# Expert blocks of 32 places on quarters of the array's columns, in a hybrid attention and mixture-of-experts trunk

## The chip, the cores and the metric

The kernel runs on one core of a Trainium2 chip. A core has five engines: TensorE (PE, matrix multiply, with its weight loads as PEld), VectorE (DVE), ScalarE (ACT), GpSimd (POOL) and SyncE (SP). Sixteen DMA engines move data between the chip's memory and the core; here SP, ACT and POOL each issue to a queue of their own (q1, q10 and q0 in the profile). The metric is the device time of one execution in microseconds.

## The reference

One decoder layer over 1024 tokens of 1024 features: RMSNorm, two gated token mixers side by side (a sliding window with sinks, and native sparse attention), residual; RMSNorm, a mixture of experts, residual; a last RMSNorm. The change touches only the experts and the last steps of their routing. In short:

```python
glog = xt @ w_group + b_group                      # 4 groups, the best one is taken
elog = (xt @ w_expert + b_expert)[its group]       # 8 experts in it, the best two are taken
ew = softmax(top2(elog)) * softmax(glog)[group]
# each token goes to 2 of 32 experts: 2048 places in all, 38 to 94 for an expert
y = (silu(xb @ w1[e]) * (xb @ w3[e])) @ w2[e]      # w1, w3: 1024 x 512, w2: 512 x 1024, float32
out = h + sum over the two experts of ew * y
```

An expert has 6.29 MB of weights (three matrices of 2 MiB). Each is used by some 64 tokens.

## The kernel before

The program is one block with a hand-written stream for each engine, tied by semaphores. Attention and merge fill the first 900 us. Then the output projection and the router run over eight tiles of 128 tokens (lines 780 to 815 on PE, `choose` and `place` on DVE): for each tile the two experts of a token, and its place in the order of its expert, are found and the token number is scattered to a table `ids_d`. The normed tokens are stored in `hn_d`.

The expert stage goes over blocks of `SLOTS = 64` places, all of one expert. DVE counts each expert's blocks (places + 63, shifted right by 6, at least 1) and sums them into `starts_i`; an increment of `routed` starts the stage. PE loops over 32 experts, and for each over its blocks, with bounds read from `starts_i`. Weights lie in three slots of `W1`, `W3` and `W2` (`NW = 3`); SP loads expert e into the slot of expert e - 3 as soon as the three uses of that are over (`load_expert`, line 340; w1 and w3 in runs of 16 KB, w2 of 4 KB). For a block b:

- POOL (1516 to 1525) copies the token numbers, which it had loaded from `ids_d`, gathers the rows of the block after next from `hn_d` into `xin` when PE has turned the rows before (`x_tr`), and loads the next numbers. `xin`, `xT` and `ids` are single buffers.
- PE (853 to 870) multiplies the turned rows `xT` with W1 into PSUM bank 0 and with W3 into bank 1. The 64 places fill half of the array's columns, so the two halves of the 512 hidden columns run in two column groups. Then it turns the next rows (`turn_rows`, 833), turns the hidden values (864) and multiplies with W2 into bank 3 (870).
- ACT (1029 to 1040) takes tanh of bank 0, copies the turned rows out of PSUM, copies the results to `ysb` and stores them with two DMAs of 64 rows in runs of 2 KB. `ysb` is one buffer: the copy waits for the stores of the block before (`y_st`).
- DVE (1364 to 1374) makes `hu` and `hv` (silu times the W3 sums), and copies the turned hidden values to `hT`.

After all blocks POOL gathers each token's two result rows from `rows_d`, they are weighted and summed, and the last norm is taken.

The first two blocks' token numbers are found on PE without `ids_d`, since the table takes too long: the first by `first_rows` (800), the second by the marks (`mark` on DVE, 1317 to 1319, and 32 matmuls on PE, 825).

## Time and profile before

| | us |
|---|---|
| median of 3 runs | 1650.41 (1647.76 to 1650.95) |
| the profiled execution | 1650.04 |
| its span | 1648.4 |
| PE busy | 1564.9 (95%) |
| PEld / DVE / ACT / POOL busy | 848.1 / 560.9 / 346.8 / 300.6 |
| DMA | 328.42 MB, mean 199 GB/s |
| granted TensorE clock, mean | 0.988 |

In a row of the timeline, "2.12 <-DMA BA<-w" in brackets means that the engine sat idle for 2.12 us until that transfer landed; "x64" are 64 instructions merged. One float32 matmul of the program is two MATMUL instructions, a transpose is one. The DMA share of a stretch is the mean busy share of the sixteen engines, and can come out a little over 1. "DMA to landing" counts from the issue of a transfer to its semaphore.

### The profile page before, as it was taken

Reading aid. Unit: us, or ns where it says so; the run is one execution under the profiler, and the core shown is the slowest. Engines: PE = TensorE matmul, PEld = TensorE weight load, DVE = VectorE, ACT = ScalarE, POOL = GpSimd, SP = SyncE. Lnnn points to the kernel's source line nnn. Section 1 sums busy time; section 2 is a strip of 40 time slices with the busy share of each in tenths; the row PEclk is TensorE's granted clock in tenths of the full one; section 3 lists DMA queues with packets and bytes.
Section 4 is the critical chain, followed back from the end, with each engine's and each line's share of the span. In section 5 each row is a group of like instructions: output and inputs, shape, how many; then the busy total and the mean of one; then the engine's idle time right before and its main releaser. Section 6 shows DMA issues by size and latency. Waiting matters only on the chain.

```text
span 1648.4 us, 21863 instructions
## 1 busy us (share of the span) xinstructions
PE 1564.9 (95%) x7698; PEld 848.1 (51%) x7699; DVE 560.9 (34%) x1542; ACT 346.8 (21%) x859; POOL 300.6 (18%) x431
## 2 busy tenths in 40 slices
PE   7999998999999999998999999799899999999986
PEld 4554544444444444444444555566466666666652
DVE  4210004766566656654222354511011111111115
ACT  3000002443343443433000111111111111111113
POOL 2000001322222222222001001221121212121114
PEclk9999999999999999998999999999999999999997
DMA  9214621553111110103443821699999989999928
GB/s 236 67 56 62 125 78 58 166 181 114 45 32 26 45 33 26 46 13 90 161 136 103 357 107 74 235 416 419 419 419 418 386 352 407 416 421 417 415 85 306
DMA packets 135914, 328.42 MB, mean 199 GB/s; under 512 B 40046, under 2 KB 80398, under 8 KB 126640
## 3 DMA queue, kind: packets, MB, share of 16 engines
q1 hardware_dynamic: 117472, 297.98, 49.5%
q0 software_dynamic: 9984, 17.62, 3.2%
q10 hardware_dynamic: 8400, 12.07, 2.1%
q8 instruction: 34, 0.56, 0.1%
q14 instruction: 24, 0.20, 0.0%
HBM read 276.09 MB, written 55.25 MB: 201 GB/s over the span
## 4 chain that ended last, share of the span: by engine, by line
PE 83%; DVE 7%; DMA 5%; issue 2%; ACT 2%; POOL 1%; SPq 1%; POOLq 0%; ACTq 0%; DVEq 0%
PE PS L856 17%; PE PS L707 12%; PE PS L591 11%; PE PS L870 9%; PE PS L745 7%; PE PS L780 7%; PE PS L693 4%; PE PS L654 4%; PE PS L673 4%; PE PS L586 3%; DMA WA<-w 2%; PE PS L833 2%; DMA BA<-hn_d,ids 1%; POOL WA L1532 1%; PE PS L573 1%
## 5 line engine op out<-in xcount | busy, mean ns | idle before, releaser
L707 PE MATMUL PS<-WA 128*128 128x512 f32 x512 | 255.0, 611 | 2.2 <-ACT WA L967 1.6
L856 PE MATMUL PS<-WA,BA 128*64 128x256 f32 x2048 | 227.6, 379 | 2.9 <-DMA WA<-w 1.5
L856 PEld LDWEIGHTS PS<-WA,BA 128*64 128x64 f32 x2048 | 173.9, 137 | 63.9 <-issue 17.3
L591 PE MATMUL PS<-WA,BA 128*128 128x512 f32 x416 | 180.1, 593 | 2.9 <-DVE WA L1090 2.9
L1450 POOL TENSOR_SCALAR BA<-BA,rin,gates 128x640 f32<-128x640 f32 (+7 forms) x128 | 99.6, 781 | 270.8 <-DVE rin L1209 270.8
L1364 DVE SCALAR_TENSOR_TENSOR BA<-BA,PS 128x256 f32<-128x256 f32 x46 | 19.4, 422 | 340.8 <-ACT BA L1029 340.8
L591 PEld LDWEIGHTS PS<-WA,BA 128*128 128x128 f32 x416 | 78.6, 190 | 99.6 <-issue 96.2
L673 PEld LDWEIGHTS PS<-ident,BA 128*128 128x128 f32 x648 | 79.4, 144 | 94.1 <-issue 86.6
L870 PE MATMUL PS<-WA,BA 128*64 128x512 f32 x512 | 116.9, 597 | 9.7 <-DVE BA L1374 8.7
L707 PEld LDWEIGHTS PS<-WA 128*128 128x128 f32 x512 | 84.6, 190 | 78.4 <-issue 67.6
L957 ACT ACTIVATE BA<-PS,ngm 128x640 f32<-128x640 f32 (+7 forms) x128 | 89.9, 702 | 130.5 <-DVE ngm L1187 126.1
L780 PE MATMUL PS<-BA 128*128 128x512 f32 x256 | 113.1, 595 | 2.3 <-DVE BA L1245 2.3
L673 PE MATMUL PS<-ident,BA 128*128 128x128 f32 x648 | 101.2, 281 | 10.8 <-ACT BA L935 5.5
L745 PE MATMUL PS<-WA 128*128 128x512 f32 x256 | 110.1, 593 | 0.7 <-ACT WA L980 0.7
L856 PE MATMUL PS<-BA 128*64 128x256 f32 x896 | 101.4, 384 | 2.9 <-DMA BA<-w 2.9
L1219 DVE COPY BA<-PS 128x512 f32<-128x512 f32 (+3 forms) x126 | 62.7, 507 | 104.8 <-PE PS L673 104.7
L856 PEld LDWEIGHTS PS<-BA 128*64 128x64 f32 x896 | 76.9, 139 | 30.8 <-issue 8.2
L1186 DVE TENSOR_REDUCE mx<-PS 128x1 f32<-128x640 f32 (+7 forms) x128 | 90.6, 708 | 4.4
L1444 POOL TENSOR_TENSOR BA<-BA,rin 128x512 f32<-128x512 f32 (+1 forms) x32 | 31.5, 986 | 327.8 <-DVE rin L1196 327.8
L654 PE MATMUL PS<-WA 64*128 64x512 f32 (+3 forms) x384 | 75.9, 500 | 7.7 <-DVE pc L1177 4.0
L745 PEld LDWEIGHTS PS<-WA 128*128 128x128 f32 x256 | 48.6, 190 | 62.2 <-issue 60.7
L1520 POOL COPY ids<-ids 128x1 int32<-128x1 int32 x45 | 8.0, 178 | 386.7 <-PE PS L833 272.9
(249 smaller groups left out, 1548.4 us busy)
## 6 DMA issues: line engine op xcount, KB each, us to landing
WA<-w SPq DMA_DIRECT2D x66, 2048.0 KB, 25.3
BA<-w SPq DMA_DIRECT2D x30, 2048.0 KB, 27.6
rows_d<-WA SPq DMA_DIRECT2D x8, 2048.0 KB, 9.5
rows_d<-BA ACTq DMA_DIRECT2D x92, 128.0 KB, 6.8
WA<-w_in SPq DMA_DIRECT2D x16, 512.0 KB, 5.6
gates_d<-WA SPq DMA_DIRECT2D x32, 256.0 KB, 2.4
WA<-gates_d SPq DMA_DIRECT2D x8, 1024.0 KB, 5.4
BA<-w_in SPq DMA_DIRECT2D x26, 256.0 KB, 6.1
```

What stands on the lines that cost most here:

```text
L591: mm = pe.matmul(PS[:, j % 4, :], ws[:, c % 6, k, :], hnT[:, k, 512 * h:512 * h + 512], start=(k == 0), stop=(k == KT - 1))
L654: mm = pe.matmul(PS[:, bank, 0:e - a], qb[rows, h, q], kz[rows, w, k0 + a:k0 + e], start=True, stop=True)
L673: mm = pe.transpose(PS[:, 4 + n % 2, P * m:P * m + P], src, ident[:, :])
L693: mm = pe.matmul(PS[DH * g:DH * g + DH, bank, :], v_sb[:, w, kb, DH * g:DH * g + DH], pT[:, SLOT0[br] + n, g, :, :], start=(br == "A" and ...
L707: mm = pe.matmul(PS[:, 6, :], gw[:, j, k, :], hnT[:, k, 512 * hf:512 * hf + 512], start=(k == 0), stop=(k == KT - 1))
L745: mm = pe.matmul(PS[:, b0 + j, :], wbr[:, dt % 2, 4 * j + r, :], o[:, r, sl], start=(r == 0), stop=(r == REP - 1))
L780: mm = pe.matmul(PS[:, 2 * (i % 2) + n, :], mT[:, i, k, :], wout[:, k, 512 * n:512 * n + 512], start=(k == 0), stop=(k == KT - 1))
L856: mm = pe.matmul(PS[DH * h:DH * h + DH, bank, 0:256], xT[:, k, :], w[par][:, k, 256 * h:256 * h + 256], start=(k == 0), stop=(k == KT - 1))
L870: mm = pe.matmul(PS[DH * n:DH * n + DH, 3, :], hT[:, j, SLOTS * h:SLOTS * h + SLOTS], W2[par][:, 2 * h + j, 512 * n:512 * n + 512], start= ...
L957: last = nc.scalar.activation(PB[:, n % 3, 0:nk], src, ACT.Exp, bias=ngm[:, v, 0:1], scale=SC, accum_out=den[:, v, 0:1])
L1186: step(dve.tensor_reduce(mx[:, v, 0:1], s[:, 0:nk], X, ALU.max))
L1450: last = g.tensor_scalar(pr, pr, rin[:, v, 0:1], gates[:, i, col:col + 1], ALU.mult, ALU.mult)
```

## The change

Blocks have 32 places. An expert has (places + 31) shifted right by 5 blocks, at least 2, and `MAXB` grows to 126. The gathered rows are 32 of 4 KB instead of 128 half rows of 2 KB, on 32 partitions. On PE the stationary operand has 32 columns, so a product is cut into four column groups: W1's two halves and W3's two halves side by side in PSUM bank 0 (partitions 0 to 63 the W1 sums, 64 to 127 the W3 sums), 32 matmuls of 256 columns in one run with one semaphore `mm13`; W2's 1024 columns in four groups of 256. The W2 product of a block (`put_out`) is issued after the W1 and W3 products of the next block and its turn of rows, and the last one after the loops. The turn of rows is eight transposes of 32 x 128. ACT copies 256 columns of results and stores them with four DMAs of 32 rows in runs of 1 KB; still one `ysb`. On POOL the ids' load of the next block stands before the gather, and the copy of the ids after the gather has landed. The first 64 places give the numbers of two blocks, so the marks go.

```diff
-SLOTS = 64
-MAXB = NE + 2 * SEQ // SLOTS
+SLOTS = 32
+MAXB = 2 * NE + 2 * SEQ // SLOTS - 2
+FIRST = 2 * SLOTS
...
-    xin = ba(8192, 8704)
...
-    ysb = ba(10752, 11264)
+    xin = BA[0:SLOTS, 8192:9216]
...
+    th = BA[0:FIRST, 9728:9984]
+    hu = BA[FIRST:2 * FIRST, 9984:10240]
+    hv = BA[0:FIRST, 10240:10496]
...
+    ysb = ba(10752, 11008)
...
     for j, (name, dst, k) in enumerate((("w1", W1, KT), ("w3", W3, KT), ("w2", W2, 4))):
-                sp.wait_ge(S[("mm1", "mm3", "y_ps")[j]], used)
+                sp.wait_ge(S[("mm13", "mm13", "y_ps")[j]], used)
...
-        pe.wait_ge(S["marks_done"], 1)
-        for m in range(TT):
...
...
         def turn_rows():
-            for c in range(4):
-                mm = pe.transpose(PS[:, 7, P * c:P * c + P], xin[:, P * c:P * c + P], ident[:, :])
+            for k in range(KT):
+                mm = pe.transpose(xT_ps[:, k, :], xin[:, P * k:P * k + P], ident[0:SLOTS, 0:SLOTS])
             mm.then_inc(S["x_tr"], 1)
...
-        def expert(e, nth, par):
-            lo = pe.value_load(starts_i[0:1, bass.ds(e, 1)], min_val=0, max_val=MAXB)
-            hi = pe.value_load(starts_i[0:1, bass.ds(e + 1, 1)], min_val=1, max_val=MAXB)
-            landed = pe.snap(nth * 16)
-            with pe.Fori(lo, hi) as b:
-                rows_in = pe.snap(b * 16 + 32)
-                pe.wait_ge(S["xT_evac"], b + 1)
-                for bank, w in ((0, W1), (1, W3)):
-                    pe.wait_ge(S[f"we{3 * par + bank}"], landed)
-                    for k in range(KT):
-                        for h in range(2):
-                            mm = pe.matmul(PS[DH * h:DH * h + DH, bank, 0:256], xT[:, k, :],
-                                           w[par][:, k, 256 * h:256 * h + 256], start=(k == 0), stop=(k == KT - 1))
-                    mm.then_inc(S["mm1" if bank == 0 else "mm3"], 1)
-                halves = [pe.snap(b * 2 + 1), pe.snap(b * 2 + 2)]
-                pe.wait_ge(S["x_blk"], rows_in)
-                turn_rows()
-                for j in range(2):
-                    pe.wait_ge(S["hid_done"], halves[j])
-                    pe.transpose(PS[:, 2 + 2 * j, 0:P], hv[:, P * j:P * j + P], ident[:, :]).then_inc(S["hT_ps"], 1)
-                pe.wait_ge(S[f"we{3 * par + 2}"], landed)
-                for j in range(2):
-                    pe.wait_ge(S["hT_done"], halves[j])
-                    for h in range(2):
-                        for n in range(2):
-                            mm = pe.matmul(PS[DH * n:DH * n + DH, 3, :], hT[:, j, SLOTS * h:SLOTS * h + SLOTS],
-                                           W2[par][:, 2 * h + j, 512 * n:512 * n + 512],
-                                           start=(j == 0 and h == 0), stop=(j == 1 and h == 1))
-                mm.then_inc(S["y_ps"], 1)
-        with pe.Fori(0, NE // NW) as e3:
+        def hidden_sums(b, par, landed):
+            pe.wait_ge(S["xT_evac"], pe.snap(b + 1))
+            for n in range(2):
+                pe.wait_ge(S[f"we{3 * par + n}"], landed)
+            for k in range(KT):
+                for q in range(4):
+                    w = (W1, W3)[q // 2][par]
+                    mm = pe.matmul(PS[SLOTS * q:SLOTS * q + SLOTS, 0, 0:256], xT[:, k, :],
+                                   w[:, k, 256 * (q % 2):256 * (q % 2) + 256], start=(k == 0), stop=(k == KT - 1))
+            mm.then_inc(S["mm13"], 1)
+            pe.wait_ge(S["x_blk"], pe.snap(b * 16 + 32))
+            pe.sem_inc(S["turn_due"], 1)
+            turn_rows()
+        def put_out(n_done, par, landed):
+            pe.wait_ge(S["hT_done"], n_done)
+            pe.wait_ge(S["y_evac"], n_done)
+            pe.wait_ge(S[f"we{3 * par + 2}"], landed)
+            for j in range(2):
+                for h in range(2):
+                    for n in range(4):
+                        mm = pe.matmul(PS[SLOTS * n:SLOTS * n + SLOTS, 3, 0:256], hT[:, j, SLOTS * h:SLOTS * h + SLOTS],
+                                       W2[par][:, 2 * h + j, 256 * n:256 * n + 256],
+                                       start=(j == 0 and h == 0), stop=(j == 1 and h == 1))
+            mm.then_inc(S["y_ps"], 1)
+        def turn_hidden(b):
+            pe.wait_ge(S["hid_done"], pe.snap(b + 1))
+            pe.sem_inc(S["turn_due"], 1)
+            for j in range(2):
+                mm = pe.transpose(hT_ps[:, j, :], hv[:, P * j:P * j + P], ident[0:FIRST, 0:FIRST])
+            mm.then_inc(S["hT_ps"], 1)
+        def expert(e, par, landed, landed_before):
+            lo = pe.value_load(starts_i[0:1, bass.ds(e, 1)], min_val=0, max_val=MAXB - 2)
+            hi = pe.value_load(starts_i[0:1, bass.ds(e + 1, 1)], min_val=2, max_val=MAXB)
+            hidden_sums(lo, par, landed)
+            if landed_before is not None:
+                put_out(lo, (par - 1) % NW, landed_before)
+            turn_hidden(lo)
+            with pe.Fori(lo + 1, hi) as b:
+                hidden_sums(b, par, landed)
+                put_out(b, par, landed)
+                turn_hidden(b)
+        for e in range(NW):
+            expert(e, e, 16, None if e == 0 else 16)
+        with pe.Fori(1, NE // NW) as e3:
             for par in range(NW):
-                expert(e3 * NW + par, e3 + 1, par)
+                expert(e3 * NW + par, par, pe.snap(e3 * 16 + 16), pe.snap(e3 * 16 if par == 0 else e3 * 16 + 16))
         for e in range(NE - NE % NW, NE):
-            expert(e, e // NW + 1, e % NW)
+            expert(e, e % NW, 16 * (e // NW + 1), 16 * ((e - 1) // NW + 1))
+        total = pe.value_load(starts_i[0:1, NE:NE + 1], min_val=2 * NE, max_val=MAXB)
+        put_out(total, (NE - 1) % NW, 16 * ((NE - 1) // NW + 1))
...
+        act.sem_inc(S["y_evac"], 1)
+        act.sem_inc(S["y_st"], 64)
         def gate_and_rows(b):
-            act.wait_ge(S["mm1"], b + 1)
-            nc.scalar.activation(th[:, :], PS[:, 0, 0:256], ACT.Tanh, scale=0.5).then_inc(S["tanh_done"], 1)
+            act.wait_ge(S["mm13"], b + 1)
+            nc.scalar.activation(th, PS[0:FIRST, 0, 0:256], ACT.Tanh, scale=0.5).then_inc(S["tanh_done"], 1)
             act.wait_ge(S["x_tr"], b + 3)
-            act.wait_ge(S["mm3"], b + 1)
-            nc.scalar.copy(xT_out, xT_ps).then_inc(S["xT_evac"], 1)
-        def put_rows(b):
-            act.wait_ge(S["y_ps"], b + 1)
-            nc.scalar.copy(ysb[:, :], PS[:, 3, :]).then_inc(S["y_evac"], 1)
-            act.wait_ge(S["y_evac"], b + 1)
-            for n in range(2):
-                act.dma_start(rows_d[bass.ds(b * SLOTS, SLOTS), 512 * n:512 * n + 512],
-                              ysb[DH * n:DH * n + DH, :]).then_inc(S["y_st"], 16)
+            nc.scalar.copy(xT, xT_ps).then_inc(S["xT_evac"], 1)
+        def put_rows(n_done, first):
+            act.wait_ge(S["y_ps"], n_done)
+            nc.scalar.copy(ysb, PS[:, 3, 0:256]).then_inc(S["y_evac"], 1)
+            act.wait_ge(S["y_evac"], n_done + 1)
+            for n in range(4):
+                act.dma_start(rows_d[bass.ds(first, SLOTS), 256 * n:256 * n + 256],
+                              ysb[SLOTS * n:SLOTS * n + SLOTS, :]).then_inc(S["y_st"], 16)
         gate_and_rows(0)
-        put_rows(0)
-        with act.Fori(1, total) as b:
-            gate_and_rows(b)
-            act.wait_ge(S["y_st"], act.snap(b * 32))
-            put_rows(b)
-        act.wait_ge(S["y_st"], act.snap(total * 32))
+        gate_and_rows(1)
+        put_rows(1, 0)
+        with act.Fori(1, act.snap(total - 1)) as b:
+            gate_and_rows(act.snap(b + 1))
+            act.wait_ge(S["y_st"], act.snap(b * 64 + 64))
+            put_rows(act.snap(b + 1), act.snap(b * SLOTS))
+        act.wait_ge(S["y_st"], act.snap(total * 64))
+        put_rows(total, act.snap(total * SLOTS - SLOTS))
+        act.wait_ge(S["y_st"], act.snap(total * 64 + 64))
         act.sem_inc(S["loop_left"], 1)
...
-        step(dve.tensor_scalar(row1, next_row[:, 0:1], float(SLOTS), float(SEQ - SLOTS), ALU.is_le, ALU.mult))
-        step(dve.tensor_scalar(place1, slot_f, row1[:, 0:1], float(SLOTS), ALU.subtract, ALU.subtract))
-        dve.tensor_tensor(mark.rearrange("p m c n -> p (m c) n"),
-                          place1.rearrange("p m c -> p (m c)").unsqueeze(2).to_broadcast([P, 2 * TT, SLOTS]),
-                          sel_no.unsqueeze(1).to_broadcast([P, 2 * TT, SLOTS]), ALU.is_equal).then_inc(S["marks_done"], 1)
...
         with dve.Fori(0, total) as b:
+            dve.wait_ge(S["mm13"], b + 1)
             dve.wait_ge(S["tanh_done"], b + 1)
-            dve.scalar_tensor_tensor(hu[:, :], th[:, :], 1.0, PS[:, 0, 0:256], ALU.add, ALU.mult).then_inc(S["hu_done"], 1)
+            dve.scalar_tensor_tensor(hu, th, 1.0, PS[0:FIRST, 0, 0:256], ALU.add, ALU.mult).then_inc(S["hu_done"], 1)
             dve.wait_ge(S["hu_done"], b + 1)
-            dve.wait_ge(S["mm3"], b + 1)
-            halves = [dve.snap(b * 2 + 1), dve.snap(b * 2 + 2)]
-            for j in range(2):
-                part = slice(P * j, P * j + P)
-                dve.scalar_tensor_tensor(hv[:, part], hu[:, part], 0.5, PS[:, 1, part], ALU.mult, ALU.mult) \
-                    .then_inc(S["hid_done"], 1)
-            for j in range(2):
-                dve.wait_ge(S["hT_ps"], halves[j])
-                dve.tensor_copy(hT[:, j, :], PS[:, 2 + 2 * j, 0:P]).then_inc(S["hT_done"], 1)
+            dve.scalar_tensor_tensor(hv, hu, 0.5, PS[FIRST:2 * FIRST, 0, 0:256], ALU.mult, ALU.mult) \
+                .then_inc(S["hid_done"], 1)
+            dve.wait_ge(S["hT_ps"], b + 1)
+            dve.tensor_copy(hT, hT_ps).then_inc(S["hT_done"], 1)
...
         def load_ids(row):
-            for n in range(2):
-                pool.dma_start(ids[SLOTS * n:SLOTS * n + SLOTS, 0:1], ids_d[bass.ds(row, SLOTS), n:n + 1],
-                               allow_slow_non_contiguous=True).then_inc(S["ids_in"], 16)
+            pool.dma_start(ids[0:SLOTS, 0:1], ids_d[bass.ds(row, SLOTS), 0:1],
+                           allow_slow_non_contiguous=True).then_inc(S["ids_in"], 16)
         pool.wait_ge(S["row_tab"], 1)
         load_ids(pool.value_load(block_row_i[0:1, 2:3], min_val=0, max_val=NE * SEQ))
-        total = pool.value_load(starts_i[0:1, NE:NE + 1], min_val=NE, max_val=MAXB)
+        total = pool.value_load(starts_i[0:1, NE:NE + 1], min_val=2 * NE, max_val=MAXB)
+        pool.wait_ge(S["ids_in"], 16)
+        g.tensor_copy(ids[0:SLOTS, 1:2], ids[0:SLOTS, 0:1]).then_inc(S["ids_held"], 1)
         with pool.Fori(2, total + 1) as b:
-            pool.wait_ge(S["ids_in"], pool.snap(b * 32 - 32))
+            pool.wait_ge(S["ids_held"], pool.snap(b - 1))
+            load_ids(pool.value_load(block_row_i[0:1, bass.ds(b + 1, 1)], min_val=0, max_val=NE * SEQ))
             pool.wait_ge(S["x_tr"], pool.snap(b + 1))
             pool.sem_inc(S["rows_due"], 1)
-            g.tensor_copy(ids[:, 1:2], ids[:, 0:1]).then_inc(S["ids_held"], 1)
-            pool.wait_ge(S["ids_held"], pool.snap(b - 1))
+            g.indirect_dma_start(xin, None, hn_d[:, :], bass.IndirectOffsetOnAxis(ap=ids[0:SLOTS, 1:2], axis=0),
+                                 bounds_check=SEQ - 1, oob_is_err=False).then_inc(S["x_blk"], 16)
+            pool.wait_ge(S["ids_in"], pool.snap(b * 16))
+            pool.wait_ge(S["x_blk"], pool.snap(b * 16 + 16))
             pool.sem_inc(S["rows_due"], 1)
-            g.indirect_dma_start(xin[:, :], None, hn_d[:, :], bass.IndirectOffsetOnAxis(ap=ids[:, 1:2], axis=0),
-                                 bounds_check=2 * SEQ - 1, oob_is_err=False).then_inc(S["x_blk"], 16)
-            load_ids(pool.value_load(block_row_i[0:1, bass.ds(b + 1, 1)], min_val=0, max_val=NE * SEQ))
```

How the streams move. PE, the loop over the blocks of an expert after its first (xT: turned rows; WA, BA: memory with weights and rows), before:

```order
L856 MATMUL PS<-WA,BA 64x256 [waits we3]
L856 MATMUL PS<-WA,BA 64x256 x15
L856 MATMUL PS<-WA,BA 64x256 [waits we4]
L856 MATMUL PS<-WA,BA 64x256 x15
L860 ISA
L833 MATMUL PS<-ident,BA 128x128 [waits x_blk]
L833 MATMUL PS<-ident,BA 128x128 x3
L863 ISA
L864 MATMUL PS<-ident,BA 128x128 [waits hid_done]
L863 REGISTER_ALU
L864 MATMUL PS<-ident,BA 128x128 [waits hid_done]
L870 MATMUL PS<-WA,BA 64x512 [waits hT_done,we5]
```

and in the changed kernel, where line 840 is W1 and W3, 821 the turn of rows, 855 W2 and 865 the turn of hidden values:

```order
L840 MATMUL PS<-WA,BA 32x256 [waits we4,we3,xT_evac]
L840 MATMUL PS<-WA,BA 32x256 x31
L843 ISA
L821 MATMUL PS<-ident,BA 128x32 [waits x_blk]
L821 MATMUL PS<-ident,BA 128x32 x7
L855 MATMUL PS<-WA,BA 32x256 [waits we2,y_evac,hT_done]
L855 MATMUL PS<-WA,BA 32x256 x15
L865 MATMUL PS<-ident,BA 128x64 [waits hid_done]
L865 MATMUL PS<-ident,BA 128x64
```

W2 stands before the turn of the block's own hidden values: it is the block before's. It also waits for the copy of the results before (`y_evac`), which it did not. This piece is an expert's first block, whose W2 still reads the expert before (`we2`).

POOL, the loop that brings the rows, before (the gather is line 1523, the ids' load 1510):

```order
L1520 COPY ids<-ids 128x1 [waits x_tr]
L1521 REGISTER_ALU
L1523 DMA BA<-hn_d,ids 128x512 [waits ids_held]
L1525 ISA
L1525 TENSOR_LOAD BA
L1525 ISA x2
L1510 ISA
L1510 DMA ids<-ids_d 64x1
L1510 ISA
L1510 DMA ids<-ids_d 64x1
```

and in the changed kernel (gather 1526, ids' load 1513):

```order
L1523 ISA [waits ids_held]
L1523 TENSOR_LOAD BA
L1523 ISA x2
L1513 ISA
L1513 DMA ids<-ids_d 32x1
L1524 REGISTER_ALU
L1526 DMA BA<-hn_d,ids 32x1024 [waits x_tr]
L1528 REGISTER_ALU
L1529 REGISTER_ALU [waits ids_in]
L1531 COPY ids<-ids 32x1 [waits x_blk]
```

The gather no longer has a copy right ahead of it, but the loop now waits for the gather's landing (`x_blk`), and the copy and the load of the next ids come between that and the next gather.

ACT, the end of its loop in the changed kernel (results to memory, then the stores), where before there were two DMAs of 64x512:

```order
L1047 REGISTER_ALU [waits y_st]
L1048 COPY BA<-PS 128x256 [waits y_ps]
L1051 ISA [waits y_evac]
L1051 DMA rows_d<-BA 32x256
L1051 ISA
L1051 DMA rows_d<-BA 32x256
L1051 ISA
L1051 DMA rows_d<-BA 32x256
L1051 ISA
L1051 DMA rows_d<-BA 32x256
```

The wait for the stores of the block before stands ahead of the copy, as it did.

## Rows read from the trace of the kernel before

**Rows 1.** The page: busy time of PE, and DMA share in 40 slices.

```profile
PE 1564.9 (95%) x7698; PEld 848.1 (51%) x7699; DVE 560.9 (34%) x1542; ACT 346.8 (21%) x859; POOL 300.6 (18%) x431
...
DMA  9214621553111110103443821699999989999928
```

**Rows 2.** Stretches: busy PE, PEld, DVE, ACT, POOL, then clock, DMA share, GB/s.

```profile
1100.00:1200.00 100.00, 92.07 (x672) 55.57 (x670) 11.17 (x40) 11.84 (x23) 18.11 (x31) 0.98 1.02 420
...
1400.00:1500.00 100.00, 97.81 (x732) 63.44 (x730) 11.19 (x40) 13.01 (x25) 20.10 (x35) 1.00 1.02 419
...
1575.00:1603.00 28.00, 27.18 (x192) 16.49 (x190) 3.51 (x14) 3.69 (x7) 4.68 (x8) 1.00 0.10 22
```

**Rows 3.** Timeline of one block: start, duration, engine, operation, idle before.

```profile
1201.33 7.11 PE L856 MATMUL PS<-WA,BA 128*64 128x256 f32 x64
...
1202.37 1.13 ACTq L1040 DMA_DIRECT2D rows_d<-BA  x2
1205.02 0.38 ACT L1029 ACTIVATE BA<-PS 128x256 f32<-128x256 f32 x1 [2.81 <-PE PS L856]
1205.43 0.42 DVE L1364 SCALAR_TENSOR_TENSOR BA<-BA,PS 128x256 f32<-128x256 f32 x1 [7.51 <-ACT BA L1029]
...
1208.88 0.53 PE L864 MATMUL PS<-ident,BA 128*128 128x128 f32 x2
...
1209.45 0.18 POOL L1520 COPY ids<-ids 128x1 int32<-128x1 int32 x1 [8.88 <-DMA ids<-ids_d]
...
1209.69 3.65 PE L870 MATMUL PS<-WA,BA 128*64 128x512 f32 x16 [0.28 <-DVE BA L1374]
...
1210.49 1.07 POOL L1523 DMA_INDIRECT BA<-hn_d,ids  x1 [0.86 <-POOL ids L1520]
...
1211.57 1.08 POOL L1510 DMA_DIRECT2D ids<-ids_d  x2
...
1213.14 7.11 PE L856 MATMUL PS<-BA 128*64 128x256 f32 x64
```

**Rows 4.** The page's costliest groups: the DVE operation that runs once a block.

```profile
L1364 DVE SCALAR_TENSOR_TENSOR BA<-BA,PS 128x256 f32<-128x256 f32 x46 | 19.4, 422 | 340.8 <-ACT BA L1029 340.8
```

**Rows 5.** Timeline of PE: first matmuls of the stage, and the last.

```profile
1050.42 4.96 PE L856 MATMUL PS<-WA,BA 128*64 128x256 f32 x43 [1.32 <-ACT BA L1017]
...
1599.50 3.65 PE L870 MATMUL PS<-WA,BA 128*64 128x512 f32 x16 [0.28 <-DVE BA L1374]
```

**Rows 6.** Timeline of PE in the router's tiles: matmuls on all 128 columns.

```profile
991.49 1.92 PE L765 MATMUL PS<-BA 128*128 128x96 f32 x16
...
993.25 10.49 PE L780 MATMUL PS<-BA 128*128 128x512 f32 x24
```

**Rows 7.** DMA queues, 1190 to 1290 us: packets, MB, share of 16 engines.

```profile
q1 hardware_dynamic: 4922, 38.14, 91.7%
```

**Rows 8.** Line 1523 (gathers), 1190 to 1290 us, issue to landing.

```profile
DMA to landing us min/median/max: 5.9/8.1/8.6
```

**Rows 9.** Line 1523, 1575 to 1606 us, after the last weights.

```profile
DMA to landing us min/median/max: 2.2/2.7/3.3
```

**Rows 10.** Line 1040 (stores of results), 1190 to 1290 us.

```profile
DMA to landing us min/median/max: 5.6/7.7/9.9
```

**Rows 11.** Line 1040, 1575 to 1606 us, after the last weights.

```profile
DMA to landing us min/median/max: 2.2/2.3/2.3
```

**Rows 12.** Timeline of POOL: one indirect DMA right behind another.

```profile
991.05 0.96 POOL L1487 DMA_INDIRECT ids_d<-pcT  x1 [0.30 <-issue]
```

**Rows 13.** Line 1525, Pool's read of the row number: ns min/median/max.

```profile
L1525 POOLq TENSOR_LOAD <-BA x45: 283/288/307, 1060.3 to 1588.1; - x45
```

**Rows 14.** Timeline before the stage: the marks on DVE and PE.

```profile
1043.05 0.23 DVE L1318 TENSOR_SCALAR BA<-pcT,BA 128x16 f32<-128x16 f32 x1
1043.32 1.23 DVE L1319 TENSOR_TENSOR BA<-BA,gates 128x1024 bf16<-128x1024 f32 x1
...
1044.69 1.02 PE L825 MATMUL PS<-winmask,BA 128*64 128x2 bf16 x32 [2.42 <-DVE BA L1319]
```

**Rows 15.** Timeline of PE: a wait for weights in the ninth expert's time.

```profile
1164.92 5.36 PE L856 MATMUL PS<-BA 128*64 128x256 f32 x32 [2.12 <-DMA BA<-w]
```

79 lines of the change are left out of this document (33 added, 46 removed).

## The prediction, made before the result was known

> **What bounds the kernel now.** I read the page's busy table and slices first [rows 1]: PE is busy 95% of the span, but from slice 27 on the DMA engines are also at 0.9 or more nearly throughout. The time before 1050 us is attention, merge and routing, of which the change touches only the last instructions. The stretches [rows 2] show the expert stage: from 1100 to 1500 us PE is busy 92 to 98%, with a DMA share of 1.02 in both stretches shown, 420 GB/s; after 1575 us, with the last weights landed, the share is 0.10. Two resources are nearly full side by side, and the chain of waits, which is mostly PE, names only one.
>
> One block in order of time [rows 3]: W1 and W3 take PE 7.11 us (64 instructions), the turn of the next rows starts 7.04 us after the first matmul, W2 8.36 us after it, the next block 11.81 us after it. There are 46 blocks [rows 4]. 46 x 11.81 = 543.3 us; the stage runs from 1050.42 to 1599.50 + 3.65 = 1603.15 us [rows 5], 552.7 us, so 9.4 us are waits, mostly for weights. Worked out from the routing of the reference's inputs, 18 experts hold 38 to 64 places and 14 hold 65 to 94. In places of 64 that is 18 + 28 = 46 blocks, as in the row; in places of 32, at least two each, 36 + 42 = 78.
>
> **PE's own work in a block.** Matmuls run two abreast now: 64 of 256 columns in 7.11 us, 0.108 each after the first's lead, where 24 full-width ones of 512 columns take 10.49 us, 0.437 each, 0.218 for 256 columns [rows 3, 6]. A pair costs what one costs. If four cost what one costs, W1 and W3 (64 instructions, 16 quartets) take 16 x 0.216 = 3.45 us and W2 (32 instructions, 8 quartets) 1.73. The turn of the rows becomes 8 transposes with 128 columns to load each; such loads pass one per 0.11 us (16 in 1.92 us less one duration of 0.27) [rows 6], 0.9 us instead of 0.5. Two transposes of the hidden values 0.4, changes of shape 0.3 (7.04 less 32 pairs of 0.216 is one of them). Sum 6.8 us, x78 = 530 us against 543.3: PE alone would gain 13 us. Halved matmuls meet 1.7 times as many blocks. W2 a block later puts tanh, two DVE operations, transposes and copy (0.38 + 0.42 + 0.5 + 0.5 + 0.5 us) behind 2.6 us of transposes and W2 and 3.45 us of the next sums; if that cover is gone the cost is the 0.8 us from L864 to L870 now [rows 3]. L840 waits for W1 and W3 together, where W1 could start alone: with weights late that delays half of 3.45 us, in the terms below. SP's reload of W2 waits for `y_ps` a block later, behind 11 us of W1 and W3 transfers in its own queue: nothing.
>
> The Trainium skill (TensorE: Matmul & The Clock Gate, Measured speedup vs the span model) gives 2.38 times for three column tiles and no figure for four. By that share, 0.79 of each tile, an estimate for the block is 8.2 us. The trace's pairs reach the whole factor, so the sum keeps 6.8.
>
> **Three loops that were covered.** Each has one buffer or one stream, so its period is a floor for the block. They have 11.81 us now and 6.8 then.
>
> Weights. From 1190 to 1290 us the weights' queue moved 38.14 MB [rows 7], 381 GB/s. An expert is 6.29 MB: 16.5 us, whatever the block size. 29 experts loaded in the stage: 478 us of transfer, under which all small transfers pass.
>
> Rows in. A gather lands 8.1 us (median) after its issue while weights flow, 2.7 when none do [rows 8, 9]. In the new order Pool waits on the gather's landing; queued behind that wait are the copy of the ids, the load of the next ids and the next gather, for which PE's turn and then ACT's copy wait. Landing to next issue: 0.2 + copy 0.18 + 0.86 [rows 3], row number 0.29 [rows 13], ids' load 0.55 (1.08 for two), gap 0.30 [rows 12]: 2.4 us. PE's turn, some 1.3 us, lies beside it. The gather has half the bytes per engine. If the 5.4 us that load adds go with the bytes, half go: landing 5.4. If they are the price of getting into a busy engine, none go: 8.1. Loop 7.8 to 10.5 us under load, 5.1 without. I take 5.6 and 8.0, near the lower end: landings already fall as low as 5.9 with 64 places [rows 8], and of an expert's three matrices one is read in rows of 4 KB and two in 16 KB, which should explain the scatter (an estimate; no row separates them).
>
> Rows out. A store lands 7.7 us (median, 5.6 to 9.9) after its issue under load, 2.3 without [rows 10, 11]. ACT's next copy of results waits for it; behind that wait stand the stores and the next tanh, for which DVE and then PE's L865 wait. Two transfers are issued in 1.13 us [rows 3], so four in 2.2 and the last 1.7 after the first. It has as many runs before it as now and half the bytes: landing 1.7 + 5.0 = 6.7 us after the first issue if bytes count, 1.7 + 7.7 = 9.4 if runs count. With 0.8 for copy and waits the loop is 7.5 to 10.2 us under load, 4.8 without. I take 8.2, by the lower end, since stores that straddle the end of a transfer meet less.
>
> The Trainium skill (DMA: Bandwidth & Descriptors, Queues, rings and completion order) says that an engine serves its queues in turn, a packet at a time. By that rule the gather, with half the packets, takes the lower bound, and the store, with as many runs as before, the upper one. Here no row shows packets one by one; the store's upper bound is rival (b).
>
> **The sum.** Under load a block goes at 8.0 us (the two loops run side by side), else at 6.8. 478 us of transfer cover 59.8 blocks, the other 18.2 take 124 us: 602 us. Another way, by experts: 18 of two blocks are held at 16.5 us by their weights, 297 us; three blocks lie between 3 x 6.8 = 20.4 and 16.5 + 6.8 = 23.3 us, 21.8 for eleven, 20.4 for the last three, behind which nothing is loaded: 301 us, together 598. I take 600: 600 - 552.7 = +47. Ahead of the stage DVE's marks (0.23 + 1.23 us and a small one) and PE's 32 matmuls (1.02 us) go [rows 14], but the first gather's 3 us still lie before the first block: -1. Behind it, four issues instead of two before the final gathers: +1. Zeroing writes 4032 rows instead of 4096, hidden under attention: nothing. The profiled execution took 1650.04 us (span 1648.4), 0.4 below the median of 1650.41. Forecast 1650 + 47 = 1697 us.
>
> **Rivals.** (a) The loops fit: with 32 places a landing takes 4 us or less beside weights, the loops stay under 6.8, three buffers even out experts, and the stage is 530 us plus today's 9 of waits, 539: 1650 - 14 = 1636 us. For it: 2.3 to 2.7 us without load, and only 13 us of true PE gain need be kept. Against: load is there for 80% of the stage and 5.9 us is the fastest gather in it. It decides where the loaded loop falls under 7 us. 13%. (b) The stores bind: runs count, loaded pace 10.2 us, 47 blocks under load, 31 x 6.8 = 211, 689 us, 1786 us. For it: stores of 9.9 us now; against: its minimum of 5.6. 12%. (c) Four abreast gives only part: block 8.2, stage 640, 1737 us, 6%; or nothing beyond pairs: 6.9 + 3.45 + 1.6 = 12 us a block, 936, 2033 us, 3%. Against both: pairs lose nothing. (d) The effects cancel, 1647 to 1653: 3%.
>
> The clock: PE waited 2.12 us for weights until 1164.92 [rows 15], and stretch 1100 to 1200 was granted 0.98 where others had 1.00 [rows 2]: a wait of that size can bring a short piece of TensorE's lower level, 1.2 GHz. The forecast puts 1 to 2 us of waiting into most loaded blocks; what that costs falls largely into those waits, so it widens the high side only.
>
> **Chances.** Forecast 63% (its own range 1665 to 1740), (a) 13, (b) 12, (c) 9, (d) 3. A measurement of this kernel tells 0.2%, 3.3 us, from no change. Faster is (a) and a little of the rest, 0.14; same 0.03; slower 0.83. The range 1655 to 1745 takes in the forecast and the first case of (c) and leaves out (a), most of (b) and the second case of (c), about 2 in 10 with a tail.
>
> **What would show it.** Right: L840's 64 instructions in 3.5 to 3.8 us; in loaded blocks PE idle by 1 to 3 us before L821 (rows not landed) or L855 and L865 (ACT late), and after the last weights a period of 6.8 us; DMA share 0.7 to 0.9 where it was 1.02; three-block experts at 21 to 23 us. Wrong: loaded periods under 7 us (a); ACT waiting over 3 us on a DMA before L1048 in each loaded block (b); L840 over 4.3 us (c).

## The result, and the profile after

The changed kernel takes 1776.84 us (median of 4 runs, 1772.84 to 1791.16) against 1650.68 for the kernel before: ratio 1.0784, 95% interval 1.0723 to 1.0846. It is slower, as predicted, but by 126 us and not by 47, outside the range of 1655 to 1745. The profiled execution has a span of 1774.0 us.

The page of the changed kernel, against [rows 1]: PE's busy share fell, the clock falls to 8 tenths again and again in the expert stage (from 1050 us on), where it never did before, and the DMA engines are no longer full. The second fence is its chain of waits.

```profile
PE 1585.2 (89%) x11974; PEld 828.3 (47%) x11975; DVE 584.2 (33%) x1543; ACT 360.9 (20%) x955; POOL 318.8 (18%) x482
...
PEclk9999999999999999999999989988989988898997
DMA  9125703451111101026364258989877888977847
```

```profile
PE 61%; DMA 22%; DVE 6%; issue 5%; ACT 2%; ACTq 2%; POOLq 1%; POOL 0%; SPq 0%; DVEq 0%
DMA BA<-hn_d,ids 13%; PE PS L704 11%; PE PS L588 10%; DMA rows_d<-BA 8%; PE PS L742 6%; PE PS L777 6%; PE PS L840 5%; PE PS L690 4%; PE PS L651 4%; PE PS L855 3%; PE PS L670 3%; PE PS L583 2%; ACTq L1051 2%; PE PS L821 1%; PE PS L570 1%
```

The gathers (BA<-hn_d,ids) and the stores (rows_d<-BA) hold 21% of the path now; before, the gathers had 1% and the stores did not show. The same stretches as in [rows 2] (busy PE, PEld, DVE, ACT, POOL, then clock, DMA share, GB/s):

```profile
1100.00:1200.00 100.00, 75.44 (x1064) 43.88 (x1060) 11.29 (x30) 10.75 (x30) 16.63 (x31) 0.88 0.91 346
...
1400.00:1500.00 100.00, 81.13 (x1166) 46.98 (x1166) 12.84 (x34) 12.67 (x34) 18.23 (x33) 0.88 0.90 343
```

PE is busy 75 and 81% where it was 92 and 98. One loaded block in order of time (start, duration, engine, operation, idle before), to be read beside [rows 3]:

```profile
1210.89 0.37 ACT L1048 COPY BA<-PS 128x256 f32<-128x256 f32 x1 [4.50 <-DMA rows_d<-BA]
1211.44 2.00 ACTq L1051 DMA_DIRECT2D rows_d<-BA  x4
...
1215.05 0.65 PE L821 MATMUL PS<-ident,BA 32*128 32x32 f32 x8 [2.31 <-DMA BA<-hn_d,ids]
1215.08 0.18 POOL L1531 COPY ids<-ids 32x1 int32<-32x1 int32 x1 [7.26 <-DMA BA<-hn_d,ids]
...
1216.69 0.54 POOL L1513 DMA_DIRECT2D ids<-ids_d  x1 [1.43 <-issue]
...
1217.59 0.95 POOL L1526 DMA_INDIRECT BA<-hn_d,ids  x1 [0.36 <-issue]
...
1217.76 3.66 PE L840 MATMUL PS<-BA 128*32 128x256 f32 x64
...
1221.20 0.37 ACT L1048 COPY BA<-PS 128x256 f32<-128x256 f32 x1 [5.09 <-DMA rows_d<-BA]
...
1224.45 0.67 PE L821 MATMUL PS<-ident,BA 32*128 32x32 f32 x8 [3.04 <-DMA BA<-hn_d,ids]
...
1225.06 3.54 PE L855 MATMUL PS<-BA 128*32 128x256 f32 x32
...
1228.53 0.33 PE L865 MATMUL PS<-ident,BA 64*128 64x64 f32 x2
...
1228.79 3.66 PE L840 MATMUL PS<-WA,BA 128*32 128x256 f32 x64
```

Both loops can be measured in it. Gather: rows there at 1215.05, next gather issued at 1217.59 (2.54 us of Pool), rows there at 1224.45 (6.86 after the issue): 9.40 us. Store: copy at 1210.89, next copy at 1221.20: 10.31 us. The block itself goes from 1217.76 to 1228.79, 11.03 us, in which W2 ran for 3.54 us for the same 32 matmuls that take 1.93 at 2.4 GHz: the granted clock over it was 0.52, which is TensorE's lower level, 1.2 GHz, and 1.00 again over the sums behind it. This block is one of the longer ones. Behind the last weights (here the rows are of PE alone) nothing of this is left:

```profile
1715.74 3.66 PE L840 MATMUL PS<-WA,BA 128*32 128x256 f32 x64
1719.33 0.68 PE L821 MATMUL PS<-ident,BA 32*128 32x32 f32 x8
1719.93 1.93 PE L855 MATMUL PS<-WA,BA 128*32 128x256 f32 x32
1721.80 0.34 PE L865 MATMUL PS<-ident,BA 64*128 64x64 f32 x2
1722.06 3.66 PE L840 MATMUL PS<-WA,BA 128*32 128x256 f32 x64
```

A block is 6.32 us there. The waits from 1060 to 1700 us (who waited for what: us, times, longest):

```profile
POOL ids L1531 <- DMA BA<-hn_d,ids: 343.2, 73, 8.1
ACT BA L1048 <- DMA rows_d<-BA: 228.7, 51, 10.4
...
POOL ids L1513 <- issue: 108.2, 74, 4.5
PE PS L821 <- DMA BA<-hn_d,ids: 79.6, 37, 5.2
```

No wait for weights is among them. The stage runs from 1050.75 to 1730.77 us, 680.0 us for 78 blocks, 8.72 each; before it was 552.7. From one block's first matmul to the next's, 56 took more than 7.3 us, 9.4 on the average, and 21 took 6.3 to 7.3, 6.8 on the average. The question for the experiments is which of the two loops makes 6.3 into 8.7, or whether the clock does.

### The profile page after: what moved, and what is told of

It reads as the page before. It is cut to its first block, busy times and chain, and to the rows that moved or that the text cites. A ratio compares the mean times of both kernels' runs of the same rounds, so it can differ in the third digit from the quotient of the medians.

```text
span 1774.0 us, 32028 instructions
## 1 busy us (share of the span) xinstructions
PE 1585.2 (89%) x11974; PEld 828.3 (47%) x11975; DVE 584.2 (33%) x1543; ACT 360.9 (20%) x955; POOL 318.8 (18%) x482
## 4 chain that ended last, share of the span: by engine, by line
PE 61%; DMA 22%; DVE 6%; issue 5%; ACT 2%; ACTq 2%; POOLq 1%; POOL 0%; SPq 0%; DVEq 0%
DMA BA<-hn_d,ids 13%; PE PS L704 11%; PE PS L588 10%; DMA rows_d<-BA 8%; PE PS L742 6%; PE PS L777 6%; PE PS L840 5%; PE PS L690 4%; PE PS L651 4%; PE PS L855 3%; PE PS L670 3%; PE PS L583 2%; ACTq L1051 2%; PE PS L821 1%; PE PS L570 1%
## 5 line engine op out<-in xcount | busy, mean ns | idle before, releaser
L840 PE MATMUL PS<-WA,BA 128*32 128x256 f32 x3456 | 207.5, 394 | 18.7 <-issue 17.9
L840 PEld LDWEIGHTS PS<-WA,BA 128*32 128x32 f32 x3456 | 120.6, 114 | 85.4 <-issue 29.0
L1375 DVE SCALAR_TENSOR_TENSOR BA<-BA,PS 64x256 f32<-64x256 f32 x78 | 32.3, 415 | 389.0 <-ACT BA L1041 389.0
L821 PE MATMUL PS<-ident,BA 32*128 32x32 f32 x632 | 55.7, 230 | 87.6 <-DMA BA<-hn_d,ids 87.6
L855 PE MATMUL PS<-WA,BA 128*32 128x256 f32 x1728 | 132.1, 458 | 0.4 <-DVE BA L1380 0.4
L704 PEld LDWEIGHTS PS<-WA 128*128 128x128 f32 x512 | 84.8, 190 | 78.3 <-issue 67.5
L821 PEld LDWEIGHTS PS<-ident,BA 32*128 32x128 f32 x632 | 47.8, 145 | 121.6 <-issue 121.6
L840 PE MATMUL PS<-BA 128*32 128x256 f32 x1536 | 91.4, 392 | 10.4 <-issue 10.3
L1380 DVE COPY BA<-PS 128x128 f32<-128x128 f32 x78 | 22.8, 292 | 194.3 <-PE PS L865 194.3
L1048 ACT COPY BA<-PS 128x256 f32<-128x256 f32 x78 | 29.0, 372 | 282.5 <-DMA rows_d<-BA 235.1
```

The lines of the kernel that those rows point to most:

```text
L704: mm = pe.matmul(PS[:, 6, :], gw[:, j, k, :], hnT[:, k, 512 * hf:512 * hf + 512], start=(k == 0), stop=(k == KT - 1))
L821: mm = pe.transpose(xT_ps[:, k, :], xin[:, P * k:P * k + P], ident[0:SLOTS, 0:SLOTS])
L840: mm = pe.matmul(PS[SLOTS * q:SLOTS * q + SLOTS, 0, 0:256], xT[:, k, :], w[:, k, 256 * (q % 2):256 * (q % 2) + 256], start=(k == 0), stop= ...
L855: mm = pe.matmul(PS[SLOTS * n:SLOTS * n + SLOTS, 3, 0:256], hT[:, j, SLOTS * h:SLOTS * h + SLOTS], W2[par][:, 2 * h + j, 256 * n:256 * n + ...
```

## Experiments

Each run is an edit of the changed kernel (1776.84 us), if nothing else is said. The ratios are against the kernel before, timed beside each run, with medians of 1650.5 to 1651.1 us. A time without an interval is one run, for an effect that was expected to be large.

**No weights.** The load of experts 3 to 31 is left out, and the first three experts' weights are used again.

```diff
                 sp.wait_ge(S[("mm13", "mm13", "y_ps")[j]], used)
+                sp.sem_inc(S[f"we{3 * par + j}"], 16)
+                continue
```

> The changed kernel with the weights of experts 3 to 31 not loaded (the first three experts' weights are used again, so the output is not the reference's). Every theory but one expects the blocks to run as behind the last weights, 6.3 us each: 78 x 6.3 = 492 us for the stage in place of 680, so 1777 - 188 = 1589, range 1580 to 1610; then both loops are long only because weights share the DMA engines. If the loops bind by themselves (unloaded store loop 4.8 plus a block's lag, as for the clock that falls in each wait) the blocks stay at 7.5 or more and the time is above 1680.

1630.41 us, above the 1580 to 1610 expected. A stretch of it (columns as above):

```profile
1200.00:1300.00 100.00, 94.36 (x1577) 57.74 (x1569) 16.36 (x44) 16.13 (x44) 24.88 (x45) 1.00 0.14 36
```

Blocks went at 6.33 us within an expert, as expected, but at 7.0 to 7.8 at each of 31 changes of expert, for which 78 x 6.3 had no term; with a slow start (8.7 and 8.0) the stage took 534 us. The clock stood at 1.00 from 1100 to 1500 us. So both loops fit while hardly anything else uses the DMA engines: they are long because weights flow beside them.

**No stores.** The results never leave the core.

```diff
-            for n in range(4):
-                act.dma_start(rows_d[bass.ds(first, SLOTS), 256 * n:256 * n + 256], ...)
+            act.sem_inc(S["y_st"], 64)
```

> The changed kernel with the four stores of each block left out (the expert results never reach memory, so the output is not the reference's); all else stands. Store theory: as with two buffers or better, 1640 to 1690. Gather theory: 1700 to 1760, with TensorE's waits for the gather grown from 79.6 us. The difference to the run with two buffers is what the stores cost as traffic, apart from the wait: under 20 us if only the wait counts, more if they slow gathers and weights down.

1759.24 us: 18 less, in the gather theory's range. 229 us of ScalarE's waiting and the whole traffic of the stores were gone, and the blocks went hardly faster. PE's waits for rows rose from 79.6 to 87.6 us. The stores by themselves do not set the time.

**Two result buffers.** The copy alternates between two buffers with a semaphore each (the loop on ScalarE takes two blocks a turn).

```diff
-    ysb = ba(10752, 11008)
+    ysb = [ba(10752, 11008), ba(11008, 11264)]
...
-            act.wait_ge(S["y_st"], act.snap(b * 64 + 64))
+            act.wait_ge(S[f"y_st{buf}"], stored)
```

> The changed kernel with two buffers for the results on their way out; a copy waits for the stores of two blocks ago. The run without stores took 1759, so the store wait by itself is worth at most about 18 us. Loop theory (stores and gathers are two loops of nearly the same length, each takes over when the other goes): 1760, range 1750 to 1775, and TensorE's wait for the gathered rows stays at 80 to 100 us. Store theory as first put: 1650 to 1700; the run without stores speaks against it, unless leaving them out changed the timing in another way.

1779.83 us, ratio 1.0753 (1.0701 to 1.0805): no gain, 5 us above the range expected. (Before the run without stores was known, the record had expected 1650 to 1700 of such an edit by the store theory, and 1737 to 1767 by the gather theory. Neither came.) Its waits:

```profile
POOL ids L1551 <- DMA BA<-hn_d,ids: 348.4, 72, 7.8
...
PE PS L821 <- DMA BA<-hn_d,ids: 98.2, 42, 3.9
```

There is no line for stores any more; the wait for rows grew from 79.6 us.

**Numbers fetched ahead.** Four columns for the numbers, each loaded two blocks ahead; the copy and the wait for the landing go.

```diff
-            pool.wait_ge(S["ids_in"], pool.snap(b * 16))
-            pool.wait_ge(S["x_blk"], pool.snap(b * 16 + 16))
-            g.tensor_copy(ids[0:SLOTS, 1:2], ids[0:SLOTS, 0:1]).then_inc(S["ids_held"], 1)
+            load_ids(pool.snap(b + 2), (col + 2) % 4)
```

> The changed kernel with the numbers of a block's rows fetched two blocks ahead into four columns, so that nothing is copied and a gather follows right on the turning of the last rows. From the landing of a gather to the issue of the next there were about 2.5 us of GpSimd work. Gather theory: up to 2 us go from each of some 50 loaded blocks, 1777 falls by 50 to 100, to 1677 to 1727. Store theory: the copies still wait for the single result buffer, the time falls by under 25 us, to 1752 or more, and the waits of ScalarE for stores grow above 228.7 us.

1760.5 us, ratio 1.0669 (1.0613 to 1.0725): 16 us, the store theory's figure. ScalarE's waits for stores grew from 228.7 to 279.6 us, PE's for rows fell from 79.6 to 38.3. The other loop took over, as the store theory had it.

**Two buffers for the rows**, on top of the numbers ahead: two gathers under way, PE branches on the block's parity.

```diff
-    xin = BA[0:SLOTS, 8192:9216]
+    xin = [BA[0:SLOTS, 8192:9216], BA[0:SLOTS, 11264:12288]]
```

> The changed kernel with two buffers for the gathered rows (numbers fetched two blocks ahead into four columns; two gathers may be under way), one result buffer as it was. Loop theory: the gather leaves the path, the single result buffer now binds each loaded block at 8 to 10 us: 1720 to 1755, ScalarE waits for stores above 250 us in all, TensorE none for the gather. Gather theory (only the gather binds; the stores never did, as leaving them out gave 17 us): 1620 to 1680.

1782.6 us, ratio 1.0797 (1.0749 to 1.0844). Its waits (PE has none for the gather):

```profile
POOL BA L1529 <- PE PS L824: 492.9, 70, 12.6
...
ACT BA L1054 <- DMA rows_d<-BA: 290.4, 56, 10.2
```

Pool waits for PE now and not for the landing: the gather is far ahead and the time is where it was. The time missed both ranges, 28 us above the loop theory's 1755: the single loop of stores gives no less than both together. It is also 22 us more than with the numbers ahead alone, clear of both intervals. Part of that is seen in the trace: the sums (W1 and W3) ran for over 5 us in place of 3.66 in 23 blocks, against 15 with the numbers ahead alone, and add up to 328 us against 314. The rest stays open.

**Both.**

> Both: two buffers for the gathered rows and two for the results, numbers fetched ahead. Loop theory: neither loop is left, the blocks go at what the weights' load and TensorE allow: load 29 x 16.5 = 478 us plus the traffic of gathers and stores (some 20 MB at 0.33 to 0.38 GB/ms, 53 to 60 us) = about 535, so 1777 - 680 + 535 = 1632, range 1610 to 1670, below the kernel before. Clock theory (the blocks are long because TensorE falls to half clock, whatever it waits for): above 1700. Weight theory with contention: 1670 to 1700 and waits of TensorE for weights appear.

1652.54 us, ratio 1.0018 (1.0002 to 1.0034): 124 us less than the changed kernel, where the two halves of the edit gave nothing each. It lies in the loop theory's range, but above its 1632: it did not come out below the kernel before. Its stretches and its waits for DMA from 1060 to 1700 us:

```profile
1200.00:1300.00 100.00, 95.63 (x1602) 57.65 (x1598) 16.94 (x45) 16.82 (x45) 22.05 (x30) 1.00 1.02 400
...
1400.00:1500.00 100.00, 89.27 (x1417) 52.80 (x1410) 14.69 (x39) 14.57 (x39) 19.01 (x26) 0.95 1.02 401
```

```profile
ACT BA L1053 <- DMA rows_d<-BA: 28.1, 14, 2.8
...
PE PS L845 <- DMA WA<-w: 10.8, 4, 2.9
```

The DMA share is back at 1.02 and the clock at 0.95 to 1.00. Blocks go at 6.33 us, 7.0 to 7.8 with a change of expert, and 8.6 on the average from 1153 to 1205 us and again from 1413 to 1464, where experts of two blocks wait for their weights. That such a wait costs clock is seen in PE's timeline there:

```profile
1162.41 5.35 PE L845 MATMUL PS<-WA,BA 128*32 128x256 f32 x64 [2.84 <-DMA WA<-w]
```

Of the 124 us, PE was busy for 44 less (510.7 us of the stage for 554.7) and waited 80 less (45.2 for 125.3). The loop theory holds, and the clock theory, which had this run above 1700, does not. Two chains of nearly equal length stand side by side in the loaded blocks; removing one shows next to nothing.

**Numbers ahead and two result buffers**, one buffer for the rows: the remaining gather loop made shorter by Pool's part alone.

> The changed kernel with two result buffers and the numbers fetched ahead, but one buffer for the gathered rows: the store loop is gone, and of the gather loop the 2.5 us of GpSimd between landing and next gather become the turning of the rows and one issue, about 1.2 us. Loop theory (turn to turn 9.3 to 10.1 us where TensorE waited for rows in the kernel with two result buffers): the loop is about 1.3 us shorter in some 40 to 50 blocks, 1780 - 50 to 80 = 1700 to 1730, TensorE still waits for the gather. If only the number of buffers counts: 1755 or more. If shortening is enough to let the weights set the pace: 1650 to 1670.

1741.21 us, ratio 1.0536 (1.0510 to 1.0562). 39 us less than with two result buffers alone, short of the 50 to 80 expected (1700 to 1730); PE still waits for rows, 73.9 us in 35 waits. The length of the loop sets the time, not only the number of buffers.

**The clock.** Four transposes that nobody reads are put between the sums and the wait for the next rows.

```diff
+            keep_busy(4)
             pe.wait_ge(S["x_blk"], pe.snap(b * 16 + 32))
```

> The changed kernel with four transposes that nobody reads (128 x 128, about 0.28 us each at full clock) between the sums of a block and the wait for the next rows. Clock theory (the 45 stretches at half clock cost some 2 us each on the path): the granted clock of the stage rises from 0.88 to 0.95 towards 1.00 and the time falls from 1777 by 40 to 90 us. Loop theory (gather loop and store loop set the pace, TensorE's slower blocks lie in waits): the clock may rise but the time stays within 15 us of 1777, or rises by up to 1.1 us for each of some 20 blocks that no loop holds.

1795.38 us, ratio 1.0887 (1.0868 to 1.0907): 18 us more, no clock gained:

```profile
1200.00:1300.00 100.00, 85.08 (x1214) 49.10 (x1210) 13.27 (x35) 12.97 (x35) 17.69 (x34) 0.91 0.82 303
```

The granted clock was 0.93 in this stretch without them and is 0.91 with them; from 1100 to 1700 us it was 0.91 and is 0.92 (the expectation started from 0.88, which only two stretches had). The loop theory allowed up to 1.1 us for each of some 20 blocks, and 18 us fits that. Since the clock did not come back, the run does not tell what the clock costs.

**Fewer transfers for the stores.** The same 128 runs of 1 KB, in one transfer or in two.

```diff
-            for n in range(4):
-                act.dma_start(rows_d[bass.ds(first, SLOTS), 256 * n:256 * n + 256],
-                              ysb[SLOTS * n:SLOTS * n + SLOTS, :]).then_inc(S["y_st"], 16)
+            act.dma_start(rows_d[bass.ds(first, SLOTS), :].rearrange("s (n c) -> n s c", n=4),
+                          ysb[:, :]).then_inc(S["y_st"], 16)
```

> The changed kernel with the results of a block stored by one transfer in place of four, with the same 128 runs of 1 KB. Issue theory (ScalarE's four issues, 1.8 to 2.0 us a block, and four completions are what makes the store loop long): the wait before the copy falls below 150 us and the time by 10 to 20 us (no more than without stores). Run theory (the number and size of runs set the landing): within 5 us of 1777, wait of ScalarE for stores unchanged at about 229 us.

> The changed kernel with the results stored by two transfers of 64 runs of 1 KB, between the four of 32 (1777) and the one of 128 (1864). If the landing grows with the runs that one transfer holds: between, 1790 to 1840, ScalarE's longest wait for stores about 12 us (10.4 with four, 16.6 with one). If only the single transfer is odd (its three-level pattern): as this one has that pattern too, near 1864; if the pattern is not the cause and two run side by side as well as four: near 1777.

One transfer: 1864.26 us, ratio 1.1288 (1.1255 to 1.1320), where both theories had at most 5 us more than the changed kernel. Two: 1965.39. ScalarE with two:

```profile
1215.49 1.22 ACTq L1051 DMA_DIRECT2D rows_d<-BA  x2
...
1235.46 0.37 ACT L1048 COPY BA<-PS 128x256 f32<-128x256 f32 x1 [16.37 <-DMA rows_d<-BA]
1235.99 1.21 ACTq L1051 DMA_DIRECT2D rows_d<-BA  x2
...
1240.98 0.37 ACT L1048 COPY BA<-PS 128x256 f32<-128x256 f32 x1 [2.81 <-DMA rows_d<-BA]
```

A store issued while weights flowed took 20 us to the next copy, the next one, in a pause of the weights (7% of the DMA engines' time from 1236 to 1241 us), 5.5. The three guesses for two transfers were wrong as well: two are worse than one. Behind the last weights the packets themselves tell it. The 128 packets of a block's store add up to 7.0 to 7.1 us of engine time in both kernels, but last 1.75 us with one transfer and 3.4 with two: that is 4 engines at work in the one and 2 in the other. (With four transfers it is 7.5 us in 1.73, while their four issues alone take 2.0 us.) Their patterns begin with a dimension of 4 and of 2, the four transfers' with one of 32. The Trainium skill (DMA: Bandwidth & Descriptors, Why a DMA increments its semaphore by 16 and not by 1) says that a transfer is spread over the largest number of engines up to 16 that divides the size of the slowest dimension on both sides. By that, 4, 2 and 16. The trace agrees for 4 and 2; for 16 it cannot tell. So this edit changed the number of engines, and does not answer the question of issues or runs that it was made for.

**W2 in its own block**, on the kernel with both buffers doubled and its direct wait (1650.85, below).

```diff
             hidden_sums(b, par, landed)
-            put_out(b, par, landed)
             turn_hidden(b)
+            put_out(pe.snap(b + 1), par, landed)
```

> The kernel with both buffers doubled and the direct wait at the start, with W2 of a block put back right behind the turning of its own hidden values, in place of a block later. ScalarE's tanh, VectorE's two products, and its copy (0.38 + 0.42 + 0.42 and about 0.3 us, with a crossing between each) then lie in front of W2, only the turning of the next rows (0.68 us) beside them. Expected by these rows: 2 to 3.5 us more for each of 78 blocks where TensorE sets the pace, 6.34 to 8.3 to 9.8, so 1650 + 78 x 2.0 to 3.5 less some 30 us that the weights' load takes back = 1775 to 1890. If W2 a block later is worth nothing: below 1670.

1769.51 us, 119 more than with W2 a block later, and 5 under the 1775 to 1890 expected. PE's and DVE's waits:

```profile
PE PS L873 <- DVE BA L1403: 70.6, 74, 1.0
...
PE PS L863 <- DVE BA L1406: 28.4, 74, 0.4
```

Only 1.0 and 0.4 us a block, but in each block, and the clock was 0.90 to 0.91 from 1100 to 1500 us: in 67 of the 78 blocks W2 or the sums took longer than at full clock. The two waits add up to 99 us of the 119, so this part of the change is worth somewhat more than its waits.

**A version beyond both.** First the second block's rows are waited for directly:

> The kernel with both buffers doubled, and the second block's rows waited for directly: there TensorE waited 5.2 us at 1060 for a signal that GpSimd gave only after it had the first numbers, and the first two blocks took 11.9 and 8.8 us. Expected: the second matmul block starts 4 to 5 us sooner, the weights' first slots come free sooner, the time falls from 1652.5 by 4 to 10 us, to 1643 to 1649. Rival (the load of weights binds the stage as a whole, DMA engines at 1.02 of their time from 1100 to 1500): within 2 us of 1652.5.

1650.85 us, ratio 1.0004 (0.9995 to 1.0013): 1.7 us less than the version before it, too little to be told from none. The rival had that: a wait of 5.2 us went, and the load of weights gave nothing back for it. Then the experts' bounds are read out of the way and the start is kept warm:

```diff
             hidden_sums(lo, par, landed, landed_before is None)
+            hi = pe.value_load(starts_i[0:1, bass.ds(e + 1, 1)], min_val=2, max_val=MAXB)
...
+                keep_busy(10)
                 pe.wait_ge(S["x_blk1"], 16)
```

> The kernel with both buffers doubled and the direct wait (1651), in which TensorE reads the end of an expert's blocks behind the sums of its first block and takes the start from the expert before (two table reads of 0.31 us stood in front of each expert, 0.66 us of idle time in 31 places), with 10 more transposes before the first sums and before the first wait, where the sums ran at half clock (5.25 and 5.35 us for 3.66). If TensorE sets the pace over most of the stage: 31 x 0.5 = 15 us and 3 us from the start, 1633 to 1640. If the load of weights does (DMA engines at 1.02): the time gained is waited for again before the sums, 1645 to 1651.

1648.38 us, ratio 0.9982 (0.9971 to 0.9992): below the kernel before by 2 us, as the load's side said. From 1060 to 1600 us PE waited for weights:

```profile
PE PS L845 <- DMA WA<-w: 20.6, 6, 5.2
...
PE PS L845 <- DMA BA<-w: 10.8, 5, 3.4
```

31.4 us in 11 waits, where it was 16.7 in 7 before the two edits. What TensorE saved it waited for again. The load of weights is what bounds this version: with a DMA share of 1.02 from 1100 to 1500 us it moves 36.4 MB of weights in the 100 us of [rows 7], 17.3 us an expert, where the kernel before moved 38.14.

## Why the prediction was wrong

**The bound before**, and weights, PE and the three loops as the things to look at: right. 78 blocks: right.

**PE's block**, 6.8 us forecast, 6.32 measured. Four abreast give the whole factor: 64 instructions in 3.66 us. Eight transposes take 0.68 and not 0.9, a change of shape shows no cost. So rival (c) is out. The Trainium skill (TensorE: Matmul & The Clock Gate, Measured speedup vs the span model) has 2.38 times for three tiles; as a guide for four it gave 8.2 us a block, and the measured 6.32 decides.

**Weights**, 16.5 us an expert: a floor that the changed kernel did not reach. Its weights' queue moved less in the 100 us of [rows 7], 20.1 us an expert, since the slots came free late:

```profile
q1 hardware_dynamic: 4070, 31.29, 80.1%
```

**Gather loop**, put at 8.0 us: the step that failed. Pool's 2.4 us were right (2.54). The landing under load was taken as 5.6, near the lower of its bounds, and it is 7.4 to 7.5. The changed kernel's landings from 1060 to 1700 us, and behind them those of the kernel with both buffers doubled from 1100 to 1500 us, where the weights never pause:

```profile
DMA to landing us min/median/max: 2.4/6.1/8.9
```

```profile
DMA to landing us min/median/max: 6.7/7.4/8.3
```

The first median is of two groups. During 41 of the 74 landings the weights' packets held 80% or more of the DMA engines, and the median of these is 7.5 us; during 21 they held less than half, and it is 3.0. So half the bytes brought the 8.1 us of [rows 8] down to 7.5 and not to 5.4, and the loop is 10.0 us under load, near its upper bound of 10.5.

**Store loop**, put at 8.2: 10.31 in the block above. Of the copies from 1060 to 1700 us, 51 waited for stores, and they came 9.3 us (median) after the copy before, 25 of them 9.5 us or more, where the bounds were 7.5 and 10.2. It was taken too short as well, by about 1 us. In the packets, the last one of a store beside flowing weights ended 7.8 us (median of 52) after the first issue, between 6.7 (bytes count) and 9.4 (runs count). The Trainium skill's rule that the prediction quotes (DMA: Bandwidth & Descriptors, Queues, rings and completion order) was read there as the lower bound for the gather and the upper one for the store. The gather came near its upper bound and the store in between, so that reading is not borne out.

**The sum under load.** "Under load a block goes at 8.0 us (the two loops run side by side)" failed with them. The forecast had 59.8 blocks at 8.0 us and 18.2 at 6.8. The run has 56 at 9.4 on the average and 21 at 6.8: 56 x 1.4 = 78 us more, where the forecast was 126 - 47 = 79 short. That the numbers of blocks agree so well is partly luck. The forecast let the load end after 478 us; the last weights landed 629 us into the stage, at 1680, with pauses in between.

Rival (b)'s 1786 lies 9 us from the result, but with the wrong cause: stores alone do not bind, as the run without them shows. Its mark, ScalarE waiting over 3 us before L1048, was met (4.5 us on the average of 51 waits) and proved only that the store loop was long, not that it was the only one. The text took a short value for both loops at once, though their bounds reached 10.5 and 10.2. The longer of two uncertain loops is more likely long than either; that is argued, and no run separates it from the two sizes.

**The clock** was said to cost little, since its slow pieces fall largely into waits. The slow pieces are real: W2 behind a wait took 3.54 us, and the 78 W2 products add up to 189 us where 78 x 1.93 = 151. In the block shown, the next gather was issued at 1226.96 while that W2 ran, so there the delay only shortened PE's next wait; with the waits gone the clock came back by itself. In the stage PE's matmuls, added up piece by piece, took 42 us longer (572 us against 530) than in the kernel with both buffers doubled. How much of that lies on the path is not settled: no run held the clock while the loops stayed.

**W2 a block later** was priced at 0.8 us a block if its cover were gone. The run without it says 119 / 78 = 1.5, about twice as much.

**Start and end**, -1 and +1: the first matmul of the stage began 0.33 us later than before, and the end took 43.2 us (1774.0 less 1730.8) against 45.2. Together that is -1.7 us where 0 was forecast.

## What to carry to other kernels

When blocks are halved, every chain with one buffer keeps its latency and now has half the block to hide in: write down each such chain's period under load, landing included, and take the upper bound of the longest one. Take its landing from times in which the big transfer flows: a median over loaded and idle times (6.1 us here) hides the one that counts (7.5). Two chains of nearly equal length hide one another: neither a wait in the profile nor a run that removes one of them tells what removing both gives, so double both before giving either up. Here that took 124 us off, to where the load of weights binds again, and no more than 2 us were left of the finer tiling's gain.
